# Neighbourhood attention in column tiles, and the experts' down weights split one block later

## What was changed

Attention: query tiles are 16 columns x 8 rows, key tiles are the same shifted by 8 columns (tile 0 holds columns 0 to 7 and 56 to 63), so the window of a query tile lies in two key tiles, and an item has 4 tiles of keys instead of 6. Queries and keys are reordered as their hi and lo parts are copied out of PSUM; the values are written to DRAM and read back in the new order; the result is put back into token order by its copy. The bias is 256 wide in three variants, is cleared once instead of for each head, and is read by 8 transfers a head into two buffers in turn. The transposed tiles of an item fill one PSUM bank, of two in turn, and leave it in one copy of 512.

Experts: ScalarE and VectorE split the down part of block b at the end of step b+1 instead of step b. The loads and TensorE's order are as before.

```diff
-        namask = at("namask", [P, GRID], 2, I32)
+        namask = at("namask", [P, 80], 182, I32)
...
+        def columns(a, t):
+
+
+            if t == 0:
+                return a.rearrange("p (r s c) -> p s r c", s=8, c=8)[:, 0:8:7]
+            return a.rearrange("p (r c) -> p r c", c=GRID)[:, :, 16 * t - 8:16 * t + 8]
+
...
-        rpb_rep = dram("rpb_rep", [NA_H, GRID, RPB_T])
+        NREP = 24
+        rpb_rep = dram("rpb_rep", [NA_H, NREP, RPB_T])
...
-        prob = at("prob", [P, 3, TOK], 164)
-        probT = at("probT", [P, 2, TOK], 173)
-        braw = at("braw", [P, 14, GRID], 179)
-        bias = at("bias", [P, 2, 14, GRID], 182.5)
+        prob = at("prob", [P, 3, 512], 164)
+        probT = at("probT", [P, 2, 512], 173)
+        braw = at("braw", [P, 2, GRID // 8, 32], 179)
+        bias = at("bias", [P, 2, 3, 256], 183)
...
+        v_dram = dram("v_dram", [SEQ, 512])
+        v_out, v_in = esem("v_out"), esem("v_in")
+        bias_in = [esem(f"bias_in{i}") for i in range(2)]
+        bias_done, scores, scores_read, smax = (esem(n) for n in ("bias", "scores", "scores_read", "smax"))
...
+        def by_columns(name, tile, to):
+
+
+            bank, to = PS[:, tile["bank"], :], to[:, tile["t"]]
+            if tile["kind"] == "featc":
+                return [(to[:, SEQ:], bank[:, 0:CTX])]
+            if name == ("q_na",):
+                return [(to[:, 0:SEQ].rearrange("p (t r c) -> p t r c", t=4, c=16), bank.rearrange("p (r t c) -> p t r c", t=4, c=16))]
+            inner = bank.rearrange("p (r c) -> p r c", c=GRID)[:, :, 8:56].rearrange("p r (t c) -> p t r c", c=16)
+            return [(to[:, P:SEQ].rearrange("p (t r c) -> p t r c", t=3, c=16), inner),
+                    (to[:, 0:P].rearrange("p (s r c) -> p s r c", s=2, c=8), columns(bank, 0))]
...
             for tile in CH[name]["tiles"]:
                 act.wait_ge(tile_done, tile["n"] + 1)
-                ctx_part = tile["kind"] == "featc"
-                cols = slice(SEQ, TOK) if ctx_part else slice(0, SEQ)
-                act.activation(hi[:, tile["t"], cols], PS[:, tile["bank"], 0:CTX] if ctx_part else PS[:, tile["bank"], :], ACT.Copy)\
-                   .then_inc(qk_hi, 1)
+                for o, src in by_columns(name, tile, hi):
+                    ins = act.activation(o, src, ACT.Copy)
+                ins.then_inc(qk_hi, 1)
...
+                for (o, src), (h, _) in zip(by_columns(name, tile, lo), by_columns(name, tile, hi)):
+                    ins = dve.tensor_tensor(o, src, h.bitcast(F), ALU.subtract)
+                ins.then_inc(emptied["D"], 1)
...
-                    if h:
-                        sp.wait_ge(bias_done, h)
-                    off = h * GRID * RPB_T + WIN_C - 1
-                    for half in range(2):
-                        sp.dma_start(braw[64 * half:64 * half + 64],
-                                     bass.AP(tensor=rpb_rep.tensor, offset=off + (1 - half) * RPB_C,
-                                             ap=[[RPB_T - 1, GRID], [RPB_C, 14], [1, GRID]])).then_inc(bias_in, 16)
+                    if h >= 2:
+                        sp.wait_ge(bias_done, 4 * (h - 1))
+
+                    off = h * NREP * RPB_T + (WIN_R - 1) * RPB_C + WIN_C // 2 - 1
+                    for r in range(WIN_R):
+                        sp.dma_start(braw[16 * r:16 * r + 16, h % 2],
+                                     bass.AP(tensor=rpb_rep.tensor, offset=off + r * (RPB_T - RPB_C),
+                                             ap=[[RPB_T - 1, 16], [RPB_C, 8], [1, 32]])).then_inc(bias_in[h % 2], 16)
                     if h == 0:
+                        load_to(sp, LAST2)
+                        wait_tiles(sp, ("v_na",))
+                        sp.dma_start(v_dram.rearrange("(t p) d -> p t d", p=P), vna[:, 0:TT, :]).then_inc(v_out, 16)
+                        sp.wait_ge(v_out, 16)
+                        by_cell = v_dram.rearrange("(r c) d -> r c d", c=GRID)
+                        for s in range(2):
+                            sp.dma_start(vna[64 * s:64 * s + 64, 0, :], by_cell[:, 56 * s:56 * s + 8, :]).then_inc(v_in, 16)
+                        for t in range(1, TT):
+                            sp.dma_start(vna[:, t, :], by_cell[:, 16 * t - 8:16 * t + 8, :]).then_inc(v_in, 16)
                         load_to(sp, LAST2 + 3)
...
-                pool.dma_start(rpb_rep, bass.AP(tensor=na_rpb.tensor, offset=0, ap=[[RPB_T, NA_H], [0, GRID], [1, RPB_T]]))\
+                pool.dma_start(rpb_rep, bass.AP(tensor=na_rpb.tensor, offset=0, ap=[[RPB_T, NA_H], [0, NREP], [1, RPB_T]]))\
...
-                for h in range(NA_H):
-                    if h >= 2:
-                        pool.wait_ge(smax, (h - 1) * TT)
-                    pool.memset(bias[:, h % 2], NEG).then_inc(bias_clear, 1)
+                pool.memset(bias[:, :, :, :], NEG).then_inc(bias_clear, 1)
...
-                    act.activation(prob[:, i % 3, SEQ:], PS[:, 2 + 5 * (i % 2), 0:CTX], ACT.Copy, scale=NA_D ** -0.5).then_inc(ctx_read, 1)
+                    act.activation(prob[:, i % 3, 256:], PS[:, 2 + 5 * (i % 2), 0:CTX], ACT.Copy, scale=NA_D ** -0.5).then_inc(ctx_read, 1)
...
-                        act.activation(probT[:, j % 2, 0:512], PS[:, 3, :], ACT.Copy).then_inc(pT_a, 1)
-                        act.activation(probT[:, j % 2, 512:], PS[:, 4, 0:CTX], ACT.Copy).then_inc(pT_a, 1)
+                        act.activation(probT[:, j % 2], PS[:, 3 + j % 2, :], ACT.Copy).then_inc(pT_a, 1)
...
-                            dve.wait_ge(bias_in, 32 * (h + 1))
-                            dve.wait_ge(bias_clear, h + 1)
-                            dve.copy_predicated(bias[:, h % 2], namask[:, None, :].to_broadcast([P, 14, GRID]), braw[:, :, :])\
-                               .then_inc(bias_done, 1)
-                            dve.wait_ge(bias_done, h + 1)
+                            dve.wait_ge(bias_in[h % 2], 16 * WIN_R * (h // 2 + 1))
+                            dve.wait_ge(bias_clear, 1)
+                            table = braw[:, h % 2]
+                            for v, tile, first, n, m in ((1, None, 0, 32, 0), (0, 0, 8, 8, 32), (0, 1, 16, 16, 40), (2, 1, 0, 16, 56), (2, 0, 16, 8, 72)):
+                                if tile is None:
+                                    o = bias[:, h % 2, v].rearrange("p (t r c) -> p t r c", t=2, c=16)
+                                    w = namask[:, m:m + n].rearrange("p (t c) -> p t c", t=2)[:, :, None, :].to_broadcast([P, 2, 8, 16])
+                                    t_in = table.rearrange("p r (t c) -> p t r c", t=2)
+                                else:
+                                    at0 = 64 if (v, tile) == (2, 0) else P * tile
+                                    o = bias[:, h % 2, v, at0:at0 + 8 * n].rearrange("p (r c) -> p r c", c=n)
+                                    w = namask[:, None, m:m + n].to_broadcast([P, 8, n])
+                                    t_in = table[:, :, first:first + n]
+                                if v == 1:
+                                    dve.copy_predicated(o, w, t_in)
+                                else:
+                                    dve.copy_predicated(o, w, t_in).then_inc(bias_done, 1)
+                            dve.wait_ge(bias_done, 4 * (h + 1))
                         dve.wait_ge(scores, i + 1)
                         if i >= 3:
                             dve.wait_ge(probT_done, i - 2)
-                        dve.scalar_tensor_tensor(out=prob[:, i % 3, 0:512].rearrange("p (j k) -> p j k", k=GRID),
-                                                 in0=PS[:, i % 2, :].rearrange("p (j k) -> p j k", k=GRID),
-                                                 scalar=NA_D ** -0.5,
-                                                 in1=bias[:, h % 2, 6 - 2 * qt:14 - 2 * qt, :],
-                                                 op0=ALU.mult, op1=ALU.add).then_inc(scores_read, 1)
+                        dve.scalar_tensor_tensor(out=prob[:, i % 3, 0:256], in0=PS[:, i % 2, 0:256], scalar=NA_D ** -0.5,
+                                                 in1=bias[:, h % 2, (qt + 1) // 2], op0=ALU.mult, op1=ALU.add).then_inc(scores_read, 1)
                         dve.wait_ge(scores_read, i + 1)
                         dve.wait_ge(ctx_read, i + 1)
                         dve.tensor_reduce(nmax[:, i:i + 1], prob[:, i % 3, :], AX.X, ALU.max, negate=True).then_inc(smax, 1)
...
-                        dve.tensor_copy(onaT[rows, h // 2, qt * P:(qt + 1) * P], PS[0:64, 5 + j % 2, 0:P]).then_inc(ona_done, 1)
+                        dve.tensor_copy(onaT[rows, h // 2].rearrange("p (r c) -> p r c", c=GRID)[:, :, 16 * qt:16 * qt + 16],
+                                        PS[0:64, 5 + j % 2, 0:P].rearrange("p (r c) -> p r c", c=16)).then_inc(ona_done, 1)
...
+                def near(k, qt):
+
+                    return k.rearrange("p (t k) -> p t k", k=P)[:, 0:4:3, :] if qt == 3 else k[:, P * qt:P * qt + 256]
+
...
```

(122 more changed lines are left out.)

## What the kernel has to compute

```python
# neighbourhood attention: kr = 8 rows, so all rows; 16 columns around the query's own
col_start = np.clip(col - NA_WIN_C // 2, 0, GRID_W - NA_WIN_C)
col_ok = (col[None, :] >= col_start[:, None]) & (col[None, :] < col_start[:, None] + NA_WIN_C)
bias = rpb.astype(jnp.float32)[:, d_row[:, None, :, None], d_col[None, :, None, :]]
bias = jnp.where(col_ok[None, None, :, None, :], bias, NEG_INF)
s_win = jnp.einsum('brqhd,brjkhd->bhrqjk', qg, kg).astype(jnp.float32) * scale + bias[None]
s_ctx = jnp.einsum('brqhd,bchd->bhrqc', qg, k_ctx).astype(jnp.float32) * scale
p = jax.nn.softmax(jnp.concatenate([s_win.reshape(b, h, rows, GRID_W, n_win), s_ctx], axis=-1), axis=-1)
o = jnp.einsum('bhrqjk,brjkhd->brqhd', p_win, vg) + jnp.einsum('bhrqc,bchd->brqhd', p_ctx, v_ctx)
# experts, for each block of rows that chose expert e
xb = h_pad[tok]
hid = jax.nn.silu(xb @ w_gate[e]) * (xb @ w_up[e])
acc = acc.at[tok].add((hid @ w_down[e]) * w[:, None])
```

## Where the time went without the edit

| | |
|---|---|
| time, median of 3 runs | 1851.2 us (1850.39 to 1858.97) |
| the profiled execution | 1856.28 us, span 1854.4 us |
| TensorE busy (PE) | 1630.8 us, 88% |
| VectorE busy (DVE) | 1007.2 us, 54% |
| ScalarE busy (ACT) | 814.8 us, 44% |
| moved by DMA | 317.29 MB, mean 171 GB/s |
| 146 to 264 us (attention items) | PE busy 112.92, DVE 96.69, ACT 72.76 us of 118.00; granted clock 0.94 |
| 1200 to 1500 us (experts) | PE busy 282.82, DVE 214.19, ACT 207.57 us of 300.00; DMA share 0.85, 294 GB/s |

### Its profile

The page is one execution under the profiler, slowest core; times in us unless marked ns, Lnnn a source line. Parts: engine busy times, 40 slices in busy tenths (PEclk is TensorE's granted clock), DMA queues, the critical chain, the costliest instruction groups (busy, mean ns, idle before and its releaser), DMA issues. The chain is left out here.

```text
span 1854.4 us, 29924 instructions
## 1 busy us (share of the span) xinstructions
PE 1630.8 (88%) x7670; PEld 1304.1 (70%) x7671; DVE 1007.2 (54%) x1224; ACT 814.8 (44%) x1076; POOL 346.9 (19%) x320
## 2 busy tenths in 40 slices
PE   4898999977888989999886879999999999999955
PEld 1786888853566867888665768877877877788732
DVE  2527862223664252333336676677676677667637
ACT  3415641134443222222213146677666677667600
POOL 1000000000000000000001024454444443354320
PEclk8898999987889989999987889999999999999978
DMA  9221121114323213322151368798788898768547
GB/s 342 86 69 30 31 59 56 61 51 137 104 84 117 91 46 99 106 92 91 69 193 54 114 216 281 246 332 291 276 307 279 286 332 312 282 239 303 196 156 330
DMA packets 119319, 317.29 MB, mean 171 GB/s; under 512 B 39590, under 2 KB 41902, under 8 KB 110544
## 3 DMA queue, kind: packets, MB, share of 16 engines
q1 hardware_dynamic: 99024, 281.00, 43.8%
q0 software_dynamic: 20224, 35.37, 5.4%
HBM read 312.09 MB, written 42.91 MB: 191 GB/s over the span
## 5 line engine op out<-in xcount | busy, mean ns | idle before, releaser
L1753 DVE TENSOR_TENSOR mlo<-wraw,mhi 128x2048 fp32r<-128x2048 f32 x156 | 355.4, 2288 | 139.0 <-ACT mhi L1689 138.7
L1689 ACT ACTIVATE mhi<-wraw 128x2048 fp32r<-128x2048 f32 x156 | 298.2, 1920 | 114.5 <-issue 69.1
L226 DVE TENSOR_TENSOR wlo<-raw,whi 128x2048 fp32r<-128x2048 f32 x51 | 116.6, 2291 | 310.3 <-ACT whi L218 310.3
L218 ACT ACTIVATE whi<-raw 128x2048 fp32r<-128x2048 f32 x51 | 97.5, 1913 | 371.2 <-PE PS L233 368.1
L231 PE MATMUL PS<-mhi,xT_hi 128*128 x544 | 220.1, 405 | 0.0
L233 PE MATMUL PS<-mlo,xT_hi 128*128 x544 | 213.9, 393 | 0.0
L232 PE MATMUL PS<-mhi,xT_lo 128*128 x544 | 212.8, 391 | 0.0
L1670 POOL DMA_INDIRECT y_dram<-ysb,slotcur x68 | 121.4, 1785 | 327.1 <-ACT ysb L1726 319.6
L231 PE MATMUL PS<-hT_hi,whi 128*128 128x512 f32 x416 | 165.2, 397 | 13.9 <-PEq L1024 6.1
L232 PE MATMUL PS<-hT_hi,wlo 128*128 128x512 f32 x416 | 164.2, 395 | 0.0
L233 PE MATMUL PS<-hT_lo,whi 128*128 128x512 f32 x416 | 164.0, 394 | 0.0
(11 more groups left out here) (357 smaller groups left out, 2958.7 us busy)
## 6 DMA issues: line engine op xcount, KB each, us to landing
wraw<-in_w_exp_gate_dram SPq DMA_DIRECT2D x104, 512.0 KB, 4.5
wraw<-in_w_exp_up_dram SPq DMA_DIRECT2D x104, 512.0 KB, 5.9
wraw<-in_w_exp_down_dram SPq DMA_DIRECT2D x52, 1024.0 KB, 5.9
raw<-in_w_in_dram SPq DMA_DIRECT2D x36, 1024.0 KB, 5.0
wmr<-in_w_mod_dram SPq DMA_DIRECT2D x32, 512.0 KB, 4.4
yb<-y_dram SPq DMA_DIRECT2D x8, 2048.0 KB, 29.2
wm<-in_w_mod_dram SPq DMA_DIRECT2D x8, 1024.0 KB, 14.4
raw<-in_w_branch_gla_dram SPq DMA_DIRECT2D x4, 1024.0 KB, 4.9
```

What stands on the lines that cost most here:

```text
L218: act.activation(whi[:, i % NSPLIT], raw[:, i % NRAW], ACT.Copy).then_inc(hi_done, 1)
L226: dve.tensor_tensor(wlo[:, i % NSPLIT], raw[:, i % NRAW], whi[:, i % NSPLIT].bitcast(F), ALU.subtract)\
L1689: act.activation(mhi[:, s, :], wraw[:, s], ACT.Copy).then_inc(mhi_done[pc], 1)
L1753: dve.tensor_tensor(mlo[:, s, :], wraw[:, s, :], mhi[:, s, :].bitcast(F), ALU.subtract).then_inc(mlo_done[pc], 1)
```

## Forecast, written ahead of the run

TensorE was taken to pace attention, VectorE close behind, and weight transfers to be near the queues' limit in the expert stage. 1851 - 30 + 1 - 13 = 1809 us, between 1788 and 1832; faster 0.94.

## Timing with the edit

Change in run time: +5.7%.

| | before | after |
|---|---|---|
| time, median | 1855.1 us (1850.39 to 1858.98) | 1961.9 us (1950.74 to 1969.06) |
| profiled span | 1854.4 us | 1948.9 us |
| PE busy | 1630.8 us, 88% | 1628.0 us, 84% |
| transposes of the attention's probabilities, first to last start | 154.5 to 263.6 us | 148.9 to 227.7 us |
| expert stage, first gate/up product to last down product | 1086.8 to 1782.7 us | 1044.7 to 1875.4 us |

The changed kernel is slower: ratio 1.0566, interval 1.0536 to 1.0596. The experts start 42 us earlier (1086.8 against 1044.7) and then take 135 us longer (830.7 against 695.9).

A forecast was written before the change was run, and what follows sets the result against it.

The forecast's parts named there:

- The attention's saving: Attention stage: TensorE's tile of 128 queries and one head falls from 3.50 to 2.55 us, 30 us saved.
- The 1 us charged for the values' way through DRAM: Beside the last projection: the value round trip through DRAM and the reordered copies cost 1 us.
- The stages ahead of the experts: Before the expert stage: 30 us saved in attention, 1 us given back for value round trip and reordered copies.
- The later down parts: Expert stage: down part one block later removes half of TensorE's 26.4 us wait for ScalarE's result copy, 13 us.
- near what the queues carry: Expert stage: the rest of TensorE's wait stays, since the weights' transfers are near the queues' limit.
- The strongest rival named in the prediction: Attention tile stays about 3.4 us, TensorE waits 0.2 us in each of 68 blocks: 1862 us; slower given 0.02.
- the 42 us of the sum: Whole kernel: 30 us from attention, 1 us back for values and copies, 13 us from later down parts.

The follow-up runs named there:

- the two kernels with 73 instructions of SyncE more: Changed kernel plus 73 SyncE instructions of satisfied waits, 1812.2 us; the same with the down part's split put back to its block, 1820.2 us.

## Looking back

### Why the prediction was wrong

**Main cause of the outcome.** The change was slower by 5.7% because it added 55 instructions to SyncE's program ahead of the experts. This moved SyncE's loop over the experts to a place where parts of it are fetched again in each round. The kernel before with 55 instructions added there that only wait for a semaphore which already has its value, and nothing else changed, took 1998.1 us against 1856.8, and its instruction fetches in the expert stage rose from 11 to 163, as in the changed kernel. The changed kernel with 73 further instructions there, which put the loop 128 instructions from its first place, took 1812.2 us against 1856.8 of the kernel before (0.9754, interval 0.9715 to 0.9793), with 11 fetches. So the moved loop cost 150 us of the changed kernel, and the rest of the change was worth 45 us.

**How the fetches reach the end.** SyncE issues all weights of the experts, three parts a block, and most steps from part to part took it 3 to 5 us of reading tables, branching and issuing. TensorE does a block in 9.3 us where it stalls on nothing (the shortest steps from one block's transposes to the next). So where the experts of neighbouring blocks are all new, SyncE has little or no slack. With the loop moved, SyncE stood 3.8 to 5.8 us in each round behind the branch that closes the loop, where it was 0.2 us before, and 1.1 to 1.9 us behind another. So one step in most rounds took about 10 us or more (29 gaps of 9.5 us or more, 5 before), and the weights were issued late. From 1200 to 1700 us DMA carried 236 GB/s instead of 292. ScalarE stood 198.6 us for gate and up weights in the stage, and TensorE was busy 497 us of the 600 from 1100 to 1700 us instead of 573. TensorE's granted clock in that stretch was 0.92 of full instead of 0.98; how much of the loss is the clock's was not measured apart.

**The attention's saving: right.** The prediction had 3.50 us an item fall to 2.55 us, by 8 value passes of 12, 4 transposes of 6 and half the window columns, and 30 us saved. The transposes' first and last starts give 3.52 us an item before (154.5 to 263.6 us, 31 steps) and 2.54 after (148.9 to 227.7), 30.3 us in all. TensorE still set the pace, at 2.51 us from scores to scores.

**The 1 us charged for the values' way through DRAM: no cost seen.** The values were written at 118.5 us and landed 4.2 us later, and the reads were issued from 122.7 to 125.2 us, ahead of the attention. The attention's transposes started at 148.9 us instead of 154.5. Of these 5.6 us the span's start explains most: TensorE's first product already started at 16.9 us instead of 20.8.

**The stages ahead of the experts: more than summed.** They gave 42 us where the prediction summed 29: 5.6 us ahead of the attention, 30.3 in it, and the other 6 behind it. In the two kernels with 73 instructions of SyncE more they gave 34 and 36 us. About 4 us of that difference lie in the attention's first items: three steps from item to item took 4.5, 4.5 and 4.0 us, at a granted clock of 0.50 (1.2 GHz of 2.4) in the first two and 0.58 over the third. The changed kernel had one such step, of 4.3 us, and then 2.5 us an item at full clock. The rest of the surplus was not traced to a cause.

**The later down parts: right in kind, too large.** The prediction gave 13 us, half of TensorE's 26.4 us of waits behind ScalarE's late result copy. Alone they gave 8.5 us (1848.3 against 1856.8, ratio 0.9958, interval 0.9931 to 0.9984), and 7.9 us on top of the attention change. ScalarE's waits for down weights went away, and TensorE's wait behind the result copy fell from 23.8 to 11.0 us between 1200 and 1700 us.

**The step that failed.** The prediction's sum held only what the changed instructions do, and took every other stretch of the program to be as before: it put the effect of the longer program on SyncE's issue of the weights at nothing. The runs showed 150 us there. The prediction also named the transfers as the limit of the expert stage ("near what the queues carry"). In the changed kernel the limit was their issue by SyncE, as the queues carried 236 GB/s in it and 300 GB/s with the loop moved on by 73 instructions. What could be read beforehand is that the diff lengthens SyncE's program ahead of a loop of 307 instructions, that SyncE's issues of weight parts stand 3 to 5 us apart, and that queue 14 fetched nothing from 1200 to 1700 us: a state that could be lost. The strongest rival named in the prediction, attention items that stay at 3.4 us and a wait of 0.2 us a block, did not happen in either part. That the rest of the change was worth 45 us, close to the 42 us of the sum, is in part luck: the attention change alone gave 37 us where 29 were summed, and the down parts 8 where 13 were.

**How the chip comes to fetch again.** In the traces, nothing was fetched from 1200 to 1700 us in one placement of the loop, and 95 to 99 packets were in the other. The fetches were of 8 KB, and 128 instructions (8 KB) more ahead of the loop changed nothing: the kernels with 0 and 128 more had 11 or 12 fetches in the expert stage, those with 55 and 183 more had 163. The Trainium skill, "Runtime: NRT & Kernel Launch", section "Instruction fetch mechanics", states that an engine holds only a small window of its instructions, in pages, and that a taken branch to a page outside it forces a fetch before execution goes on. The traces agree in kind: the pauses of SyncE stand behind branches, the longest behind the one that closes the loop. The same section of the Trainium skill gives blocks of 16 KB, of which two are held, for the engines other than TensorE. By two pieces of that size the loop with 183 more would be held like that with 128 more, and it was not, so the measurement decides for pieces of 8 KB.

A loop of 307 instructions lies in three such pieces or in four, by where it begins. Counted from the start of SyncE's program as it is built, the loops that begin at 934 and 1062 lie in three, and those at 989 and 1117 in four. That three are held and four are not fits all seven kernels but is an inference: only two placements within a piece were run, give or take one instruction, so where the border lies stays open.

### What to carry to other kernels

Count what a diff adds to each engine's program ahead of a hardware loop, and above all to the engine that issues the loads: compare the lines of instruction fetches on the page before and after, and the gaps between issues. If the fetches jump, move the loop by some waits that already hold, in an idle stretch of that engine (here 73 instructions gave 150 us) before the change itself is judged. A shorter loop may be held at every placement; no run here tried it.

### What the runs showed of the hardware that was not expected

- 55 instructions that do nothing and take 4 us in an idle stretch of SyncE cost 141 us of 1857, in a stage that begins 840 us later.
- In the slow placement SyncE stood 3.8 to 6.5 us a round behind the branch that closes its loop, in the fast one 0.2 us (1200 to 1700 us, all seven kernels).
- The cost fits a period of 128 instructions: 0 and 128 more are fast (11 or 12 fetches in the expert stage), 55 and 183 more are slow (163 fetches). The kernel before took nearly the same with 55 and with 183 more, 1998.1 and 2003.8 us.
- The other queue of instruction fetches, queue 8, moved packets of 16 KB (40 packets, 0.66 MB, before) and had 38 to 40 of them in all seven kernels, whatever the placement. Which engine they serve is not shown.
